# Gate projections of two token mixers by seven block products instead of eight

**Trace summary.** How to read it: one execution, slowest core, us unless ns; L and a number is a source line. 1 busy time by engine, 2 the same in 40 slices (tenths; PEclk the granted TensorE clock), 3 DMA queues, 4 the chain that set the end, 5 groups by cost and what they waited for, 6 DMA issues and landing times.

```text
span 2102.6 us, 24040 instructions
## 1 busy us (share of the span) xinstructions
PE 2067.5 (98%) x9428; PEld 1673.4 (80%) x9428; DVE 1213.7 (58%) x2477; ACT 421.9 (20%) x805; POOL 597.8 (28%) x456
## 2 busy tenths in 40 slices
PE   7999999999999999999999999999999999999997
PEld 4877888688876888687788888588868868888865
DVE  6555577745666356746523567776676642345445
ACT  3334211022110111033240311031102323122101
POOL 0100266403753265300000066405650000003540
PEclk9999999999999999999999999999999999999998
DMA  9673476765767565752434466766574343435432
GB/s 379 252 270 120 191 280 261 274 254 216 294 244 291 205 235 195 286 185 100 161 120 160 152 231 270 286 228 254 220 272 179 140 160 121 160 132 188 150 135 75
DMA packets 61551, 437.85 MB, mean 208 GB/s; under 512 B 6976, under 2 KB 8768, under 8 KB 40448
## 3 DMA queue, kind: packets, MB, share of 16 engines
q1 hardware_dynamic: 28608, 317.82, 39.5%
q0 software_dynamic: 32256, 117.45, 15.6%
q10 hardware_dynamic: 576, 1.05, 0.1%
HBM read 434.20 MB, written 2.10 MB: 208 GB/s over the span
## 4 chain that ended last, share of the span: by engine, by line
PE 94%; DVE 3%; DMA 1%; issue 1%; POOL 1%; SPq 1%; ACT 0%; DVEq 0%; POOLq 0%; ACTq 0%
PE lin L1991 27%; PE small_ps L2137 18%; PE lin L2137 13%; PE small_ps L2202 6%; PE lin L2238 5%; PE lin L2202 5%; PE small_ps L1991 5%; PE lin L2472 3%; PE pstat L2114 1%; PE lin L2397 1%; PE small_ps L2491 1%; DMA rec<-in_ada_pe 1%; PE small_ps L2114 1%; PE lin L2351 1%; DVE proj L1183 1%; PE small_ps L2364 1%
## 5 line engine op out<-in xcount | busy, mean ns | idle before, releaser
L1991 PE MATMUL lin<-h,ring 128*128 128x256 f32 x1920 | 421.8, 381 | 4.4 <-ACT h L1030 2.4
L1991 PEld LDWEIGHTS lin<-h,ring 128*128 128x128 f32 x1920 | 363.7, 191 | 57.9 <-issue 8.2
L654 POOL TENSOR_TENSOR proj<-ring 128x1024 f32<-128x1024 f32 x51 | 120.1, 2355 | 864.4 <-PE lin L2137 690.1
L1136 DVE CUSTOM_DVE_ANT_0 ada_ring<-ada_ring,crow 128x1024 f32<-128x1024 f32 x224 | 265.5, 1219 | 33.9 <-DMA ada_ring<-in_ada 33.4
L639 POOL DMA_DIRECT2D ada_ring<-in_ada x224 | 121.3, 542 | 558.4 <-DVE sums L1136 523.9
L2137 PE MATMUL small_ps<-ring,h 128*128 128x256 f32 x864 | 195.5, 379 | 0.4
L2137 PEld LDWEIGHTS small_ps<-ring,h 128*128 128x128 f32 x864 | 163.9, 190 | 23.7 <-issue 1.5
L2137 PE MATMUL lin<-proj,sq 128*128 128x256 f32 x672 | 153.9, 379 | 0.0
L2137 PEld LDWEIGHTS lin<-proj,sq 128*128 128x128 f32 x672 | 127.7, 190 | 17.3
L1991 PE MATMUL lin<-rec,ring 128*128 128x258 f32 (+2 forms) x592 | 135.9, 380 | 0.0
L1991 PEld LDWEIGHTS lin<-rec,ring 128*128 128x128 f32 x592 | 112.2, 190 | 16.4
(11 more groups left out here) (465 smaller groups left out, 3013.3 us busy)
## 6 DMA issues: line engine op xcount, KB each, us to landing
ring<-in_w SPq DMA_DIRECT2D x66, 2048.0 KB, 8.4
ada_ring<-in_ada POOLq DMA_DIRECT2D x224, 512.0 KB, 5.9
ring<-in_w2a SPq DMA_DIRECT2D x30, 1536.0 KB, 7.7
ring<-in_gates SPq DMA_DIRECT2D x12, 2048.0 KB, 7.7
ring<-in_w2d SPq DMA_DIRECT2D x12, 1408.0 KB, 7.2
ring<-in_mproj SPq DMA_DIRECT2D x8, 2048.0 KB, 7.7
ring<-in_mtok SPq DMA_DIRECT2D x4, 2048.0 KB, 8.4
ring<-in_branch SPq DMA_DIRECT2D x4, 2048.0 KB, 7.6
```

Source lines behind the costliest of these rows:

```text
L654: W(combined_weights(j, 0), b12, b11, ALU.subtract).then_inc(s_weights_combined, 1)
L1136: V.tensor_tensor_reduce(w, w, crow[:, 0 if s < FIRST2 else 1], 1.0, 0.0, ALU.mult, ALU.add, sums[:, s % 3, b:b + 1]).then_inc(s_ada_used, 1)
L1991: ins = mm(dst, w[:, lo:lo + m], rhs(k), start=k == 0, stop=k == nk - 1)
```

**Starting point.**

- median of 3 runs (lowest, highest): 2105.99 us (2104.12, 2108.05)
- profiled execution, from its first to its last instruction: 2102.6 us
- busy: TensorE, VectorE, ScalarE, GpSimd: 98%, 58%, 20%, 28%
- TensorE's share of the chain that ended last: 94%
- mean granted TensorE clock: 0.997

**Reference program.**

```python
proj = h @ w_in
(a, q, k, v, qi, ki, wi, hq, hf, hi, hg, gates) = jnp.split(proj, MIX_SPLITS, axis=-1)
...
g = jax.nn.sigmoid(gates.reshape(B, S, 3, D_MODEL))
merged = (g[:, :, 0] * (y_a @ w_branch[:POOL_WIDTH])
          + g[:, :, 1] * (y_b @ w_branch[POOL_WIDTH:POOL_WIDTH + ATTN_WIDTH])
          + g[:, :, 2] * (y_c @ w_branch[POOL_WIDTH + ATTN_WIDTH:]))
return merged @ w_out
```

**Change tried.** The gates of a mixer are made in six blocks of 512 gates. In a block the weights are cut in two along the inputs and in two along the gates, and the activations in two along the inputs and in two along the tokens (128 each). The four results of a block (2 halves of the gates by 2 halves of the tokens) come from seven products of the quarters instead of eight. Each product is 8 matmul calls with a 128x128 weight tile and 128 tokens moving. Three engines get work for it:

- GpSimd makes four sums of weight quarters for each block (128 x 1024 elements each). Three of them lie in `ada_ring`, so the loads of modulation weights stop ahead of a mixer and go on after it; the fourth replaces a weight quarter in its slot.
- VectorE makes the sums of the activations once for a mixer (eight operations of 128 x 256), in the middle of the levels, and seven additions of 128 x 256 for each block, from PSUM.
- ScalarE copies one product of each block and no longer the units. The sigmoid of the first four blocks is one operation as before; those of the last two are one each.

VectorE's reciprocal of 128 x 1024 in the norm of the recurrence is cut in two, with additions of a block between the halves. The new waits tie the products, the sums and the copies together.

```diff
+        GATE_ORDER = (1, 5, 6, 2, 7, 3)
+        GATE_SUMS = ("sum_2", "sum_2_5", "c11", "sum_3", "c22", "c12", "c21")
+        def gate_bank(s, n):
+            place = {5: 0, 1: 1, 2: 1, 3: 1, 6: 2, 7: 2, 4: 2}[n]
+            return lin[(unit0[s, "branch"] + place) % NBANK][:, 0:T]
...
+            def combine_gates(s):                      # GpSimd
...
+                for b in range(GATE_BLOCKS):
...
+                    if b:
+                        pool.wait_ge(*product_made(s, b - 1, 5))
+                    W(t1, b12, b11, ALU.subtract).then_inc(s_gate_weights, 1)
...
+                    if b:
+                        pool.wait_ge(*product_made(s, b - 1, 6))
+                    W(t2, b22, t1, ALU.subtract).then_inc(s_gate_weights, 1)
+                    W(t3, b22, b12, ALU.subtract).then_inc(s_gate_weights, 1)
...
+                    if b:
+                        pool.wait_ge(*product_made(s, b - 1, 4))
+                    W(t4, b21, t2, ALU.subtract).then_inc(s_gate_weights, 1)
...
+                def gate_first_sums(b):                # VectorE
+                    dve.wait_ge(*product_made(s, b, 6))
+                    dve.wait_ge(*taken(unit0[s, "gates"] + 2 * b))
+                    gate_added(gate_sum_2, gate_bank(s, 6), gate_first)
+                    dve.wait_ge(s_gate_added, sums_made(before + b, "sum_2"))
+                    gate_added(gate_sum_2_5, gate_bank(s, 5), gate_sum_2)
+                    dve.wait_ge(*product_made(s, b, 2))
+                    gate_added(gate_tiles(b, 0, 0), by_unit(gate_bank(s, 2)), by_unit(gate_first))
+                def gate_last_sums(b):
+                    dve.wait_ge(*product_made(s, b, 7))
+                    gate_added(gate_sum_3, gate_bank(s, 7), gate_sum_2)
...
                     else:
                         V.tensor_tensor(q_l, q, xc[:, 4:8], ALU.mult)
                         V.tensor_tensor(k_l, key, xc[:, 0:4], ALU.mult).then_inc(s_level_ready, 1)
+                    if n == 2:
+                        combine_mixer_h(s)
+                    if n == 6:
+                        gate_first_sums(0)
                     if n > 1:
                         add_level(n - 1)
+                    if n == 6:
+                        gate_last_sums(0)
                 add_level(6)
+                gate_first_sums(1)
...
                     V.tensor_reduce(small[:, at:at + 4], lg, AX, ALU.max, negate=True).then_inc(s_logits_max, 1)
+                gate_last_sums(1)
...
+                for b in (2, 3):
+                    gate_first_sums(b)
+                    gate_last_sums(b)
...
-                def gate_unit(m):
-                    w = slot_of(by_name[s, "gates"], m // 2 // SLOTS, m // 2 % SLOTS)
-                    b = bank(ug + m)
-                    for c in range(2):
-                        ins = tile_sum(b[:, c * T:(c + 1) * T], w, (2 * (m % 2) + c) * KD * P, KD, rhs)
-                    ins.then_inc(s_unit, 1)
+                def gate_part(b, n, weight, moving):   # TensorE
+                    out = gate_bank(s, n)
+                    for u in range(2):
+                        for k in range(4):
+                            ins = mm(out[:, u * P:(u + 1) * P], weight[:, u, k * P:(k + 1) * P], moving(k),
+                                     start=k == 0, stop=k == 3)
...
+                def gate_last_part(b):
...
+                    pe.wait_ge(s_gate_weights, 4 * done + 4)
+                    pe.wait_ge(s_gate_added, sums_made(done, "sum_2"))
+                    gate_part(b, 7, t3, lambda k: mixer_h(2, k))
+                    pe.wait_ge(s_gate_added, sums_made(done, "c11"))
+                    gate_part(b, 3, b22, lambda k: mixer_h(3, k))
+                    pe.wait_ge(s_gate_added, sums_made(done, "sum_3"))
+                    gate_part(b, 4, t4, lambda k: h[:, 4 + k, P:T])
...
                 level(4)
-                gate_unit(0)
+                gate_first_part(0)
                 level(5)
-                gate_unit(1)
+                gate_last_part(0)
                 level(6)
-                gate_unit(2)
+                gate_first_part(1)
                 pe.wait_ge(s_level_added, nth(pe, s_level_added, 4))
...
-                gate_unit(3)
-                gate_unit(4)
+                gate_last_part(1)
+                gate_first_part(2)
```

More of the change, by code:

```diff
@@ L303, in build @@
         s_table_scaled = sem("token_table_scaled")
+        s_gate_weights = sem("gate_weights_combined")
+        s_mixer_h_combined = sem("mixer_h_combined")
+        s_gate_product = sem("gate_products")
+        s_gate_added = sem("gate_products_added")
+        s_gate_sigmoid = sem("gate_sigmoid")
         followed = {}
@@ L504, in build, with mixers_before, gate_blocks_before, product_made @@
         first_kept, partial_2, partial_3, first_gate, first_up, second_gate = [att[:, i] for i in range(6)]
+        gate_first, gate_sum_2, gate_sum_2_5, gate_sum_3 = [proj[:, QI + i] for i in range(4)]
+        GATE_BLOCKS = 6
+        GATE_ORDER = (1, 5, 6, 2, 7, 3)
+        GATE_SUMS = ("sum_2", "sum_2_5", "c11", "sum_3", "c22", "c12", "c21")
+        def mixers_before(s):
+            return subs[:s].count("mix")
+        def gate_blocks_before(s):
+            return GATE_BLOCKS * mixers_before(s)
+        def product_made(s, b, n):
+            if n == 4:
+                return s_unit, unit0[s, "gates"] + 2 * b + 2
+            return s_gate_product, len(GATE_ORDER) * (gate_blocks_before(s) + b) + GATE_ORDER.index(n) + 1
+        def sums_made(block, name):
+            return len(GATE_SUMS) * block + GATE_SUMS.index(name) + 1
+        def gate_quarter(s, b, c, half):
+            return quarter((by_name[s, "gates"].first + b) % SLOTS, c, half)
+        def gate_sums(s, b):
+            t1, t2, t4 = [ada_ring[i][:].rearrange("p (u kf) -> p u kf", u=2) for i in range(3)]
+            return t1, t2, gate_quarter(s, b, 1, 0), t4
+        def mixer_h(i, k):
+            if i < 2:
+                return crow[:, 0, i * 512 + k * P:i * 512 + (k + 1) * P]
+            return proj[:, 21 + k // 2, k % 2 * P:k % 2 * P + P] if i == 2 else (proj[:, 23], sd[:])[k // 2][:, k % 2 * P:k % 2 * P + P]
+        def mixer_h_halves(i):
+            if i < 2:
+                whole = crow[:, 0, i * 512:(i + 1) * 512].rearrange("p (k t) -> p k t", k=4)
+                return whole[:, 0:2], whole[:, 2:4]
+            pair = (proj[:, 21], proj[:, 22]) if i == 2 else (proj[:, 23], sd[:])
+            return [v.rearrange("p (k t) -> p k t", k=2) for v in pair]
+        def gate_bank(s, n):
+            place = {5: 0, 1: 1, 2: 1, 3: 1, 6: 2, 7: 2, 4: 2}[n]
+            return lin[(unit0[s, "branch"] + place) % NBANK][:, 0:T]
+        def gate_tiles(b, c, tt):
+            return big[:, 4 * b + c:4 * b + 4:2, tt * P:tt * P + P]
+        def by_unit(v):
+            return v.rearrange("p (u t) -> p u t", u=2)
         def product_bank(s, n, width=T):
@@ L630, in _, with ada_issue @@
             ada_issued = [0]
-            def ada_issue(used):
-                while ada_issued[0] < min(used + ADA_SLOTS, ADA_N * len(subs) - FIRST_GATE):
+            def ada_issue(used, most=ADA_N * len(subs)):
+                while ada_issued[0] < min(used + ADA_SLOTS, most, ADA_N * len(subs) - FIRST_GATE):
                     n = ada_issued[0]
@@ L639, in ada_issue, with most_before_mixer @@
                     pool.dma_start(ada_ring[n % ADA_SLOTS][:], I["ada"][n]).then_inc(s_ada_dma[n % ADA_SLOTS], 16)
+            def most_before_mixer(s, f):
+                return ada_before(f + 1) if s + 1 < len(subs) and subs[s + 1] == "mix" else ADA_N * len(subs)
+            def combine_gates(s):
+                ph, before = by_name[s, "gates"], gate_blocks_before(s)
+                W = nc.gpsimd.tensor_tensor
+                used = ada_before(ffn_before(s))
+                ada_issue(used, used)
+                pool.wait_ge(s_ada_used, min(used, ADA_N * len(subs) - FIRST_GATE))
+                for b in range(GATE_BLOCKS):
+                    n, done = ph.first + b, before + b
+                    t1, t2, t3, t4 = gate_sums(s, b)
+                    b11, b12, b21, b22 = [gate_quarter(s, b, c, half) for half in range(2) for c in range(2)]
+                    pool.wait_ge(s_weights[n % SLOTS], (n // SLOTS + 1) * 16)
+                    if b:
+                        pool.wait_ge(*product_made(s, b - 1, 5))
+                    W(t1, b12, b11, ALU.subtract).then_inc(s_gate_weights, 1)
+                    pool.wait_ge(s_gate_weights, 4 * done + 1)
+                    if b:
+                        pool.wait_ge(*product_made(s, b - 1, 6))
+                    W(t2, b22, t1, ALU.subtract).then_inc(s_gate_weights, 1)
+                    W(t3, b22, b12, ALU.subtract).then_inc(s_gate_weights, 1)
+                    pool.wait_ge(s_gate_weights, 4 * done + 2)
+                    if b:
+                        pool.wait_ge(*product_made(s, b - 1, 4))
```

(142 more changed lines are left out.)

**After the run.** Run time went up by 0.7%.

The kernel with the change takes 2120.69 us (median of 4 runs, 2116.90 to 2125.85) against 2106.84 us before (4 runs). The ratio is 1.007, with a 95% interval of 1.0056 to 1.0084: 12 to 18 us slower. The profiled execution spans 2124.1 us against 2102.6 us; it is the slowest of the four, so the spans lie further apart than the medians.

What follows compares the result with a forecast made beforehand. TensorE alone was taken to bound the mixers. Saving 8.1 us less 7.2 us of waiting gives 0.9 us a mixer, about 2 us in all: 2104 us, between 2095 and 2112.

Steps and rivals of the forecast that it cites:

- The saving, 8.1 us a mixer: In each mixer, 42 products of 1.78 us (74.8 us) replace twelve gate units (82.9 us), saving 8.1 us.
- The two places of the waits: Block 0's product 7 behind level 6's preparation, block 1's product 4 behind the attention logits: about 3.6 us each.
- the order as a cause: In each mixer VectorE works in order, so sums in blocks 0 and 1 stand behind earlier work: 7.2 us.
- The step that failed first: In the mixers, GpSimd's sums take 9.4 us against TensorE's 12.5 us a block, so most blocks should flow.
- The step that failed next: In each mixer, waits cost TensorE 7.2 us, never given back; 8.1 less 7.2 leaves 0.9 us.
- The rival of the prediction: Late VectorE sums and ScalarE copies at twelve block borders, 1.0 us each, give 2116 us; chance of slower 0.23.

**Why the prediction was wrong.**

It forecast 2104 us, 2 us faster; the kernel became 12 to 18 us slower, at 2120.69 us. The main cause: TensorE, which ran through the mixers without a gap, now stops for 10.5 us in each of them for additions that VectorE reaches too late (21.1 us in all), and each of the two long stops is followed by products at half the clock (another 5.5 to 6.0 us a mixer). Together that is more than the 7.8 us that the seven products save. A mixer was to become 0.9 us shorter and became 8.5 us longer: 3.6 us of the gap are waiting beyond the 7.2 us that were forecast, and 5.5 us are busy time of TensorE behind the stops, most of it at half the clock, which the forecast put at nothing.

Point by point:

- **The saving, 8.1 us a mixer, was right.** It took the price of a product of 8 calls with 128 columns from a level, 1.78 us. The new products took 1.79 us, and with VectorE's additions moved and GpSimd's sums cut to 8 of 512 columns the stretch from level 4 to the branch products took 91.50 us instead of 99.34 us, with TensorE busy throughout: 7.84 us.
- **The two places of the waits were right, and so was the order as a cause.** Block 0's product 7 was said to wait about 3.6 us behind the preparation of level 6, block 1's product 4 as long behind the attention logits. With GpSimd's sums made narrow these waits measured 2.98 and 3.26 us. Moving these additions in VectorE's program, and one copy of ScalarE with them, turned the change from 12 to 18 us slower into 3 to 8 us faster than the kernel before; the mixers became 7.6 and 10.6 us shorter.
- **The step that failed first: VectorE's durations were taken from a mixer in which GpSimd had no work.** The prediction set GpSimd's 9.4 us of sums against TensorE's 12.5 us a block, found room, and asked no more of them. But a sum that runs on GpSimd held up VectorE's operations that read both inputs from SBUF: 0.69 us became 2.01 to 2.83 us, 1.2 us became 3.25 us. The waits grew to 5.37 and 4.31 us, and a third, of 1.09 us, came in block 4. With GpSimd's sums cut to 8 of 512 columns a mixer took 102.6 us instead of 107.8 us, and the ratio to the kernel before fell from 1.0070 to 1.0006. The additions of products, whose price the prediction took from a VectorE operation with one input in PSUM, did keep their 0.42 us. The kernel before shows the hold-up in a feed-forward sublayer, had the prediction looked there: by VectorE's and GpSimd's timelines the same operation takes 2.55 us beside a sum of GpSimd and 0.95 us without one.

```profile
1328.33 0.95 DVE L1183 TENSOR_TENSOR proj<-ring,proj 128x768 f32<-128x768 f32 x1
...
1335.26 2.55 DVE L1183 TENSOR_TENSOR proj<-ring,proj 128x768 f32<-128x768 f32 x1 [2.70 <-POOL proj L674]
```

```profile
1325.18 1.81 POOL L675 TENSOR_TENSOR proj<-ring 128x768 f32<-128x768 f32 x1
...
1335.18 1.80 POOL L675 TENSOR_TENSOR tok<-ring 128x768 f32<-128x768 f32 x1
```

  The Trainium skill, "SBUF — State Buffer", section "Who interferes with whom", has this as a rule: a VectorE instruction with two SBUF inputs contends with a GpSimd instruction that reads SBUF, one with at most one SBUF input, outside VectorE's two-port modes, does not. By that rule the trace agrees: after the change the level's product with a mask (L1887), which reads PSUM and one SBUF tile, kept its 0.69 us between two additions of SBUF tiles that took 2.38 and 2.01 us.
- **The step that failed next: a wait was priced as its own length.** The prediction put 7.2 us of waiting into a mixer and no more. In the changed kernel TensorE is also busy for 97.03 us in a stretch that needs 91.50 us, at a mean granted clock of 0.94: after the stops of 5.37 and 4.31 us the clock stood at the lower of its two levels, 1.2 instead of 2.4 GHz, and 16 records took 3.78 us instead of 1.95 us. The stop of 1.09 us had no such effect. With products of constants put into the two long stops, and nothing else changed, the granted clock stayed at 1.00, a mixer took 103.6 us instead of 107.8 us, and the ratio to the kernel before was 1.0024 instead of 1.0070. Either failed step alone turns the forecast gain into a loss: the mixer without the hold-up (102.6 us) and the one without the half clock (103.6 us) are both longer than the 99.3 us before. The Trainium skill, "TensorE: Matmul & The Clock Gate", section "HAM oscillation — how this bites in real kernels", describes a kernel whose matmuls start again at the low clock after each of its waits for data; the trace agrees behind the two long stops, with the 3.78 us, and not behind the one of 1.09 us (2.05 us).
- **The rival of the prediction was wrong in its place.** It let the time rise to 2116 us by waits at all block borders. There were three waits in each mixer and none at the other borders. The third, 1.09 us ahead of block 4's product 4, is of the rival's kind, but it was small and gone with the narrow sums. All three are waits for a bank: by the diff, products 6, 7 and 4 of a block share one, so product 7 waits until VectorE has read product 6, and product 4 until it has read product 7.

With the parts as measured, the first mixer is 99.3 us, less 7.8 for the products, plus 10.8 of waiting, plus 5.5 at the half clock: 107.8 us. The 5.5 us is what TensorE was busy beyond 91.50 us, so the sum has to meet the stretch; that it is the clock rests on the run with products of constants in the stops, which gave 4.2 and 4.4 us a mixer back, most of it but not all.

**What to carry to other kernels.**

A change that takes work from an engine without gaps and gives small additions to an in-order engine can be decided, as here, by where those additions stand in that engine's program; look for each one at what stands ahead of it, and price a stop of TensorE with the half clock that may follow it. Take the durations of an engine from a stretch in which its neighbours are as busy as they will be after the change. Here the same arithmetic went from 0.7% slower to 0.27% faster by moving the additions of two blocks and one copy.

**What the hardware showed that was not expected.**

- VectorE's operations on two SBUF tiles of 128 x 512 took up to 2.83 us while GpSimd summed weights, and 0.69 us otherwise; the multiplication with one input in PSUM (0.69 us) was not touched. GpSimd's sums went from 2.36 to as much as 2.79 us at the same places, so both lose.
- The granted clock fell behind stops of TensorE of 2.98, 3.26, 4.31 and 5.37 us (16 records took 3.78 us instead of 1.95 us behind two of them), and not behind one of 1.09 us. With the additions moved, one of 2.20 us between turns of attention weights was followed by the low clock in the first mixer (20 records in 4.03 us) and by the full clock in the second (2.40 us); what made the difference is not shown.
- Products of constants that fill a stop (8.1 us of them in a mixer) did not lengthen it: from the start of level 5 to block 0's product 7 it was 7.32 us with and without them. By the clock alone they made the two mixers 8.6 us shorter.
